# Sums of squares from ScalarE's accumulator, another tile order in the first norm, three tiles kept as residuals, and a last norm in two passes

**Profile.** How to read it: one execution, slowest core, us unless ns; L and a number is a source line. 1 busy time by engine, 2 the same in 40 slices (tenths; PEclk the granted TensorE clock), 3 DMA queues, 4 the chain that set the end, 5 groups by cost and what they waited for, 6 DMA issues and landing times.

```text
span 849.6 us, 13224 instructions; the slowest of 8 cores (838.6 to 849.6 us)
## 1 busy us (share of the span) xinstructions
PE 760.9 (90%) x4404; PEld 396.6 (47%) x4404; DVE 502.8 (59%) x780; ACT 345.9 (41%) x597; POOL 246.3 (29%) x317
## 2 busy tenths in 40 slices
PE   2586798968888988999999899999999999999992
PEld 1333345434343544444444345766666644444441
DVE  7597889899955667853374575222222245666565
ACT  3469575757538337644534623211111102111211
POOL 5523522453213233220333011111100024433443
PEclk9999798889989999999999899999999999999996
DMA  6997640646386458253457822999944062232212
GB/s 176 188 178 144 189 159 26 174 87 186 100 185 161 101 121 174 94 129 80 99 119 128 188 81 87 212 184 190 181 76 76 4 227 96 100 117 85 100 50 75
DMA packets 49874, 108.81 MB, mean 128 GB/s; under 512 B 7432, under 2 KB 25608, under 8 KB 49296
## 3 DMA queue, kind: packets, MB, share of 16 engines
q0 software_dynamic: 11456, 39.59, 28.8%
q1 hardware_dynamic: 33024, 63.53, 24.0%
q10 hardware_dynamic: 5328, 4.85, 1.7%
HBM read 114.99 MB, written 32.61 MB: 174 GB/s over the span
## 4 chain that ended last, share of the span: by engine, by line
PE 60%; DVE 14%; issue 8%; ACT 7%; DMA 7%; POOL 2%; SPq 1%; DVEq 0%; ACTq 0%; POOLq 0%
PE ps L949 35%; PE ps L1136 9%; PE ps L774 5%; PE ps L821 4%; PE ps L787 3%; DMA h_d<-s_X 3%; DMA s_wgu<-wgu 3%; ACT s_dres L1553 2%; DVE s_bst L1586 2%; PE ps L797 1%; DVE s_dres L2052 1%; DVE s_dres L2038 1%; DVE s_X L1630 1%; DVE s_U L1677 1%; DVE s_qB L1696 1%
## 5 line engine op out<-in xcount | busy, mean ns | idle before, releaser
L949 PE MATMUL ps<-s_hT,s_wgu 128*128 128x512 bf16 (+3 forms) x1760 | 323.5, 345 | 10.9 <-DMA s_wgu<-wgu 8.2
L949 PEld LDWEIGHTS ps<-s_hT,s_wgu 128*128 128x128 bf16 x1760 | 173.7, 99 | 151.8 <-issue 26.5
L1136 PE MATMUL ps<-s_wd,s_gT 128*128 128x512 bf16 x704 | 152.3, 379 | 1.0 <-DVE s_gT L1831 1.0
L1395 ACT ACTIVATE s_stmp<-ps 128x512 f32<-128x512 f32 (+3 forms) x110 | 56.6, 514 | 160.5 <-PE ps L949 149.3
L1831 DVE TENSOR_TENSOR s_gT<-s_stmp,ps 128x346 bf16<-128x346 f32 (+3 forms) x73 | 38.9, 533 | 130.7 <-PE ps L949 130.7
L1136 PEld LDWEIGHTS ps<-s_wd,s_gT 128*128 128x128 bf16 x704 | 68.7, 98 | 84.2 <-issue 1.6
L774 PE MATMUL ps<-s_hT,s_win 128*128 128x512 bf16 (+1 forms) x448 | 94.0, 364 | 0.6 <-ACT s_ess L1260 0.6
L1553 ACT ACTIVATE s_dres<-s_dres,s_rs 128x512 f32<-128x512 f32 (+1 forms) x34 | 25.8, 806 | 140.8 <-POOL s_rs L752 140.8
L630 POOL DMA_DIRECT2D s_wgu<-wgu x50 | 28.4, 567 | 179.9 <-PE ps L949 135.0
L1831 DVE TENSOR_TENSOR s_gst<-s_stmp,ps 128x512 bf16<-128x512 f32 x37 | 25.3, 684 | 83.8 <-ACT s_stmp L1395 43.6
L787 PE MATMUL ps<-s_win,s_hT 128*128 128x512 bf16 x256 | 66.2, 412 | 0.2 <-DVE s_qB L1696 0.2
(11 more groups left out here) (188 smaller groups left out, 980.3 us busy)
## 6 DMA issues: line engine op xcount, KB each, us to landing
s_wgu<-wgu POOLq DMA_DIRECT2D x50, 512.0 KB, 7.8
s_dres<-h_d SPq DMA_DIRECT2D x16, 512.0 KB, 4.2
y_p<-s_dres SPq DMA_DIRECT2D x32, 256.0 KB, 2.3
s_X<-xp SPq DMA_DIRECT2D x14, 512.0 KB, 5.2
h_d<-s_X SPq DMA_DIRECT2D x14, 512.0 KB, 3.6
h_d<-s_Rr SPq DMA_DIRECT2D x14, 512.0 KB, 5.3
s_Rr<-h_d SPq DMA_DIRECT2D x12, 512.0 KB, 5.2
s_wd<-wd POOLq DMA_DIRECT2D x11, 512.0 KB, 15.0
```

The costliest lines, as they stand in the source:

```text
L949: m = e.matmul(ps[:, b, 0:N], lhsT=wgu[:, x, g, k, :], rhs=hT[:, k, c0:c0 + N], start=(k == 0), stop=(k == 7))
L1136: t = e.matmul(ps[0:P, b, :], lhsT=gT[:, f, c0:c0 + P], rhs=wd[:, f, 512 * half:512 * half + 512], start=(f == 0), stop=(f == NF - 1))
L1395: e.activation(out=stmp[:, 0:N], in_=ps[:, M.bank("gu", f, t, 0), 0:N], func=AF.Silu).then_inc(*up("act_done", "ev", "gu", f, t, 0))
```

**Starting point.**

| what | value |
|---|---|
| median of 3 runs | 853.95 us (850.92 to 855.48) |
| the profiled execution | 851.18 us, span of its slowest core 849.6 us |
| TensorE, VectorE, ScalarE, GpSimd busy | 760.9, 502.8, 345.9, 246.3 us |
| 0 to 20 us: TensorE, VectorE, ScalarE busy | 5.18, 15.36, 7.80 us |
| 20 to 40 us | 9.61, 10.24, 8.90 us |
| 40 to 60 us | 16.49, 19.44, 15.26 us |
| 60 to 160 us | 83.84, 84.56, 66.25 us |
| 160 to 300 us | 121.44, 108.92, 83.34 us |
| 300 to 420 us | 114.93, 73.79, 65.78 us |
| 500 to 800 us | 298.95, 118.43, 58.48 us |
| TensorE waits for the cast of a normed tile | 28.5 us in 9 waits, longest 6.5 us |

**Computes.**

```python
hp = _layer_norm(jnp.concatenate([meta, x_prompt], axis=1), ln_in_g, ln_in_b)   # 16 meta rows, then 2048
hs = _layer_norm(x_sample, ln_in_g, ln_in_b)
# layer
proj = h @ w_in                    # x-branch | gate | q | k | v | output gate | forget low rank
y_lru = rg_lru(causal_conv(x_lru)) * gelu(g_lru)
o, s = gla_chunks(q, k, v, log_a)                                 # 4 heads, dv = 128
o = o * rsqrt(mean(o * o, -1) + 1e-6)                             # per head
y_gla = (o * gn_g) * silu(g_gla)
mix = concat(y_lru, y_gla) @ w_out
h = layer_norm(alpha * h + mix, ln1_g, ln1_b)
h = layer_norm(alpha * h + (silu(h @ wg) * (h @ wu)) @ wd, ln2_g, ln2_b)
```

**Change tried.** The first norm takes its tiles in the order 1, 2, 3, 4, 0; the transposes of tiles 1 to 4 come first on TensorE, and tile 0's stands behind the first projection. Tiles 1 to 3 are normed in the three residual buffers and stay there for `mix`: their stores and reloads go. The store of tiles 4 and 0, and with them the loads of x tiles 5 to 7, wait for the first convolution (`us`, 0). All copies into `hT` are ScalarE's. The squares are four instructions of one head each, with `accum_out`; VectorE adds only the epsilon. In the last norm VectorE does all elementwise work, in two passes, where ScalarE normalised, and GpSimd and VectorE each had a half of scale and shift. Some filler products and weight loads move, and one small ScalarE instruction stands ahead of all.

```diff
+    XO = [1, 2, 3, 4, 0] + list(range(5, 17))
     def xslot(t):
-        return (0, 1, 2, 3, 4)[t] if t < 5 else (0, 1, 4)[(t - 5) % 3] if t < 11 else (t - 11) % 2
+        return (0, 2, 3, 5, 1)[t] if t < 5 else (0, 1, 4)[(t - 5) % 3] if t < 11 else (t - 11) % 2
...
-    def on_act(L, t):
-        return L == 1 or t >= 5 or t % 2 == 0
...
# sync_prog
-        for t in range(5):
-            spill_h(t)
-            if t < 2:
-                load_x(t_of(1, t))
-        load_x(t_of(1, 2))
+        w.wait_ge(*at("us", 0))
+        spill_h(4)
+        spill_h(0)
+        load_x(5)
+        load_x(6)
+        load_x(7)
         spill_h(5)
...
-        load_r(0)
         spill_h(8)
         load_x(11)
-        load_r(1)
-        load_r(2)
         load_vb(0, 1)
...
# pe_prog
-        for t in range(5):
+        for t in XO[:4]:
             T(0, t)
...
                 proj(wx[c], 0, 128, hc, ps[:, b, :], "xl", n, c)
+                if (n, c) == (0, 0):
+                    T(0, 0)
+                    w.wait_ge(*at("ev", "T", 0, 0))
+                    b = room("as")
+                    lowrank(small, b, 32, "as")
...
# act_prog, square(g)
-            e.activation(out=osh[:, :, 0:128], in_=ps[:, M.bank("o", g), :].rearrange("p (h v) -> p h v", v=128), func=AF.Square,
-                         scale=128.0 ** -0.5).then_inc(*up("act_done", "osq", g))
+            for h in range(4):
+                t = e.activation(out=osh[:, h, 0:128], in_=ps[:, M.bank("o", g), 128 * h:128 * h + 128], func=AF.Square,
+                                 scale=128.0 ** -0.5, accum_out=ssq[:, g % 2, h:h + 1])
+            t.then_inc(*up("act_done", "osq", g))
...
# dve_prog, rsum(g)
-            e.tensor_reduce(out=ssq[:, g % 2, :], in_=osh[:, :, 0:129], axis=mybir.AxisListType.X, op=ALU.add).then_inc(*up("dve_done", "ssq", g))
+            e.tensor_scalar(out=rms[:, g % 2, :], in0=ssq[:, g % 2, :], scalar1=RMS_EPS, scalar2=None, op0=ALU.add).then_inc(
+                *up("dve_done", "ssq", g))
...
# dve_prog, first norm
-        for t in range(6):
-            if t < 5:
-                stats(0, t)
-            if t >= 1:
-                fin(0, t - 1)
-            if t >= 3 and not on_act(0, t - 2):
-                evT(0, t - 2)
+        for i in range(6):
+            if i < 5:
+                stats(0, XO[i])
+            if i >= 1:
+                fin(0, XO[i - 1])
...
# dve_prog, last norm
-            h1 = slice(512, 1024)
-            w.wait_ge(*at("nm2", ix, 1))
-            e.tensor_tensor(out=t[:, h1], in0=t[:, h1], in1=g2[:P, h1], op=ALU.mult).then_inc(*up("dve_done", "yg1", ix))
-            w.wait_ge(*at("yg1", ix))
-            e.tensor_tensor(out=t[:, h1], in0=t[:, h1], in1=b2[:P, h1], op=ALU.add).then_inc(*up("dve_done", "y", ix, 1))
+            w.wait_ge(*at("st2", ix))
+            for half in range(2):
+                cs = slice(512 * half, 512 * half + 512)
+                e.scalar_tensor_tensor(out=t[:, cs], in0=t[:, cs], scalar=mv[:P, x, 0:1], in1=g2[:P, cs], op0=ALU.subtract,
+                                       op1=ALU.mult).then_inc(*up("dve_done", "yg", ix, half))
+            w.wait_ge(*at("rd2", ix))
+            for half in range(2):
+                cs = slice(512 * half, 512 * half + 512)
+                w.wait_ge(*at("yg", ix, half))
+                e.scalar_tensor_tensor(out=t[:, cs], in0=t[:, cs], scalar=rs[:P, x, 0:1], in1=b2[:P, cs], op0=ALU.mult,
+                                       op1=ALU.add).then_inc(*up("dve_done", "y", ix, half))
```

More of the change, by code:

```diff
@@ L29 @@
 SEMS = ("ld_pv ld_id ld_tri ld_gw ld_w0 ld_w1 ld_w2 ld_w3 ld_w4 ld_w5 ld_w6 ld_w7 ld_wo ld_g0 ld_g2 "
-        "ld_x0 ld_x1 ld_x2 ld_x3 ld_x4 ld_r0 ld_r1 ld_r2 sp_h0 sp_h1 sp_h2 sp_h3 sp_h4 sp_r0 sp_r1 sp_r2 "
+        "ld_x0 ld_x1 ld_x2 ld_x3 ld_x4 ld_x5 ld_r0 ld_r1 ld_r2 sp_h0 sp_h1 sp_h4 sp_r0 sp_r1 sp_r2 "
         "ld_sc ld_sl ld_S0 ld_S1 ld_vb st_vs st_gs st_cv st_cx st_osm st_gp ld_f0 ld_f1 ld_f2 ld_f3 ld_wd st_t0 st_t1 ld_gt "
@@ L161, in build_once @@
     pvec = tile("pvec", [128, NPV], F32)
-    dvec = tile("dvec", [128, 17], F32)
+    dvec = tile("dvec", [128, 18], F32)
     nhalf = tile("nhalf", [128, 1], F32)
@@ L253, in seq @@
         return 16 if n == 0 else 32
+    XO = [1, 2, 3, 4, 0] + list(range(5, 17))
+    XIX = {t: i for i, t in enumerate(XO)}
     def xslot(t):
-        return (0, 1, 2, 3, 4)[t] if t < 5 else (0, 1, 4)[(t - 5) % 3] if t < 11 else (t - 11) % 2
+        return (0, 2, 3, 5, 1)[t] if t < 5 else (0, 1, 4)[(t - 5) % 3] if t < 11 else (t - 11) % 2
     def xtile(t):
         q = xslot(t)
-        s = (X[:, 0, :], X[:, 1, :], Rr[:, 0, :], Rr[:, 1, :], X4[:, 0, :])[q]
+        s = (X[:, 0, :], X[:, 1, :], Rr[:, 0, :], Rr[:, 1, :], X4[:, 0, :], R2[:, :])[q]
         P = 32 if t == 0 else 128
@@ L289, in lnix @@
     def lnix(L, t):
-        return t % 2 if L == 0 else 2 + UIX[t] % 2
+        return XIX[t] % 2 if L == 0 else 2 + UIX[t] % 2
     def lnprev(L, t, k):
         if L == 0:
-            return t - k if t >= k else None
+            return XO[XIX[t] - k] if XIX[t] >= k else None
         i = UIX[t]
@@ L299, in hbuf @@
     def hbuf(L, t):
-        return hb[:, t % 2, :] if L == 0 and t < 5 else hb[:, L, :]
+        return hb[:, XIX[t] % 2, :] if L == 0 and t < 5 else hb[:, L, :]
     def hbprev(L, t):
         if L == 0:
-            return None if t < 2 else (0, t - 2) if t < 5 else (0, 4) if t == 5 else (0, t - 1)
-        return (0, 3) if UIX[t] == 0 else (1, UO[UIX[t] - 1])
-    def on_act(L, t):
-        return L == 1 or t >= 5 or t % 2 == 0
+            i = XIX[t]
+            return None if i < 2 else (0, XO[i - 2]) if i < 5 else (0, XO[i - 1])
+        return (0, 4) if UIX[t] == 0 else (1, UO[UIX[t] - 1])
     def xrows(t):
@@ L337, in llast @@
         return max(LOADS[l], key=lambda ft: FIX[ft])
-    LOADAT = {(2, "start"): (0, 1), (2, "r0"): (2,), (2, "r1"): (3, 4, 5), (2, "x1"): (6, 7), (2, "hl"): (8,), (2, "y0"): (9,),
[1 row of a table removed]
+    LOADAT = {(2, "start"): (0, 1), (2, "u3"): (2,), (2, "r0"): (3,), (2, "r1"): (4, 5), (2, "x1"): (6, 7), (2, "hl"): (8, 9),
[1 row of a table added]
               (3, "start"): (15, 16), (3, "r0"): (17, 18), (3, "r1"): (19, 20), (3, "x1"): (21,), (3, "hl"): (22,),
               (3, "y0"): (23, 24), (3, "y1"): (25, 26), (3, "y2"): (27, 28, 29), (3, "y3"): (30, 31)}
-    FILLAT = {(2, "k"): 0, (2, "w0"): 1, (2, "g2"): 1, (2, "t0"): 1, (2, "kt"): 1, (2, "w1"): 1, (2, "b0"): 1, (2, "a1"): 1, (2, "b1"): 1,
+    FILLAT = {(2, "k"): 0, (2, "w0"): 1, (2, "g2"): 1, (2, "t0"): 1, (2, "kt"): 1, (2, "w1"): 1, (2, "b0"): 1, (2, "b1"): 1, (2, "c1"): 1,
               (2, "a2"): 1, (2, "b2"): 1, (2, "a3"): 1, (2, "gg0"): 1, (2, "gg2"): 1,
@@ L392, in load_r @@
                 w.wait_ge(*at("cast", 1, back))
-            elif q < 2:
-                w.wait_ge(*at("sp", 0, 2 + q))
-                w.wait_ge(*at("cast", 0, 2 + q))
             src = 0 if u == 16 else u + 1
@@ L408, in sync_prog @@
             e.dma_start(out=rows[i][0:128:32, :], in_=lnrow[i]).then_inc(*land("ld_g0", "lnrow", i))
-        for t in range(5):
+        for t in XO[:5]:
             load_x(t)
@@ L588, in rstd @@
             w.wait_ge(*at("st", L, t))
-            if (L, t) == (0, 0):
+            if (L, t) == (0, XO[0]):
                 w.wait_ge(*at("nhalf"))
@@ L601, in pool_prog @@
         w.wait_ge(*at("gw0"))
[L602 to L606, removed]
+        for i in range(5):
+            rstd(0, XO[i])
+            if i < 4:
+                load_win(i)
         e.dma_start(out=tri[:], in_=tri_in).then_inc(*land("ld_tri", "tri"))
@@ L664, in ytk @@
                 w.wait_ge(*at("ytok", g - 2))
-            e.tensor_tensor(out=rms[:, g % 2, :], in0=ssq[:, g % 2, :], in1=nhalf[:, 0:1].to_broadcast([128, 4]), op=ALU.pow).then_inc(
+            e.tensor_tensor(out=rms[:, g % 2, :], in0=rms[:, g % 2, :], in1=nhalf[:, 0:1].to_broadcast([128, 4]), op=ALU.pow).then_inc(
                 *up("pool_done", "rms", g))
@@ L687, in pool_prog @@
             ub(n, 3)
+            load_at(n, "u3")
             if n >= 1:
@@ L703, in pool_prog @@
             load_at(n, "y0")
-            for c in range(4):
+            for c in range(3):
                 hlast(n, c)
-            if n == 3:
-                M.same(("osm", "hl"), ("hl", 3, 3))
             if nx:
@@ L710, in pool_prog @@
             load_at(n, "r2")
+            hlast(n, 3)
+            if n == 3:
+                M.same(("osm", "hl"), ("hl", 3, 3))
+            load_at(n, "h3")
             ytk(4 * n + 1)
@@ L741, in pool_prog @@
             x = ix % 4
-            t = dres[:P, ix % 6, :]
             w.wait_ge(*at("st2", ix))
             if ix >= 4:
-                w.wait_ge(*at("nm2", ix - 4))
+                w.wait_ge(*at("y", ix - 4, 1))
             e.tensor_scalar(out=rs[:P, x, 0:1], in0=mv[:P, x, 1:2], scalar1=LN_EPS, scalar2=None, op0=ALU.add).then_inc(
@@ L750, in pool_prog @@
```

(96 more changed lines are left out.)

**Forecast.** It took the start as VectorE-bound, the mixer as bound by VectorE, ScalarE and TensorE in turn, and the gate, up and down products as TensorE-bound. 3 + 2 + 2 + 3.3, about 10 us, gave 844 us, range 838 to 852.

**Effect.** New time over old: 0.9868, so faster.

The kernel after takes 842.19 us (median of 4 runs, 841.15 to 843.27) against 853.95 us before; the ratio is 0.9868, 95% interval 0.9831 to 0.9906. Some runs are slower, on all cores of one die and at a lower granted clock, like one of before at 921.98 us (with it the median of before is 854.72 us); they are left out of every median, ratio and range in this document. The forecast of 844 us was close in sum, and wrong in most of its terms.

A forecast was written before the change was run, and what follows sets the result against it.

The forecast's parts named there:

- 3 us at the start: Before the first projection: tile 0's two elementwise passes, 1.28 us each, leave VectorE's path, as does a copy into hT; 3 us gained.
- 2 us from the squares: Mixer blocks: 16 reductions become small additions, freeing VectorE of about 8 us; ScalarE pays 11 us in all; 2 us gained.
- 2 us from transfers and waits: Three stores and three reloads of 512 KB and prolonged cast waits go: perhaps 2 us, partly taken back by later tile loads.
- 3.3 us at the end: Behind the last statistics: four passes of about 0.65 us, some 2.8 us, replace a chain ending after 6.1 us; 3.3 us gained.
- nothing on other engines counts in the down products except behind the last one: Gate, up and down products: bound by TensorE, so gains on other engines count only behind the last product.
- the way to a slower kernel: Tile 5 late behind the convolution, or ScalarE's 11 us on blocks 0 and 1: 8 to 15 us lost, near 858 us; slower 0.06.

**Why the prediction was right in the sum and wrong in its terms.**

The time fell by about 12 us to 842.2 us (ratio 0.9868). **The main cause is the last norm in two passes on VectorE.** Put alone into the kernel before, it gave 840.7 us and the same ratio. It shortened the stretch from the last down matmul to the end from 16.2 us to 8.1 us, and to 7.7 us with the whole change. All else that the change does came out about even: 18.7 us lost in block 0 against 21.3 us won in the start, the later blocks and the gate and up products (medians over the cores; the measured time is that of the slowest core, so its fall is not their exact sum).

That the forecast of 844 us, about 10 us gained, came out is luck. Its four terms, 3 us at the start, 2 us from the squares, 2 us from transfers and waits and 3.3 us at the end, were in truth 1.9 us, 0 to 3 us, a loss of 18.7 us and 8.5 us, and some 18 us won in block 2 and in the gate and up products were in no term.

- *The end, forecast 3.3 us: measured 8.5 us.* The step that failed is that nothing on other engines counts in the down products except behind the last one, so that only the last tile's own chain shrinks. That chain did shrink by 3.4 us. The other 5.1 us were a queue: VectorE, waiting for ScalarE inside each tile, held a tile for 9.2 to 9.5 us against TensorE's 9.5 us, and had a 16-row tile in ninth place which cost TensorE 2.6 us and VectorE 9.75 us. It came to the last sum 5.2 us after TensorE had made it. With the small tile put first and the old norm kept, the last stretch was 11.1 us; with the new norm VectorE holds a tile for about 6.2 us and waits 3.26 us for TensorE on the last one.
- *Transfers and waits for a cast, forecast 2 us won less something: measured a loss of 18.7 us in block 0.* This was the step that was wrong in sign. Dropping three stores and three reloads was isolated by no run, and nothing of it is to be seen: with the new wait taken out, blocks 0 and 1 took 79.6 and 85.6 us, before 79.3 and 85.0 us. The new wait for the first convolution moved the landing of tile 5, the first x tile loaded inside block 0, to 74 us. The wait held back a 64 KB store until 41 us; that store took 14.7 us while weights were under way, and the 512 KB load into the same buffer came only then and took 18.2 us. VectorE stood still for 17.68 us, and through it GpSimd and TensorE (15.2 us). Taking out that one wait gave 824.0 us, ratio 0.9668 to the kernel before; the load was then issued 23 us earlier. The prediction named this as the way to a slower kernel, at 8 to 15 us lost; it came, larger, and the time fell all the same because of terms that it did not have.
- *Moved weight loads and filler products, not in the sum: 7.5 us in block 2.* I passed over them as rearrangement. Before, on core 7, TensorE waited 8.0 us for FFN weights in block 2, three times, and the work behind each wait ran slowed. With the old places put back into the new kernel block 2 took 126.7 us against 119.2 us and the whole 848.3 us.
- *The transpose of tile 10 one product later, not in the sum: 5.1 us won, 5.7 us when it was put back.* The same step failed here: in the gate and up products, too, another engine counted. The move ends a 3.4 us wait of TensorE for a cast on ScalarE and the slow matmuls behind it. Put back, the stretch from block 3 to the down products took 346.3 us against 340.6 us and the whole 848.0 us. Its wait was among the 28.5 us of waits for casts in the kernel before; I had the sum and did not ask where the largest ones stood.
- *The squares, forecast 2 us: not resolved, 0 to 3 us.* With one square and the reduction put back the kernel took 844.1 us, with an interval that overlaps that of the change. Block 1 took 1.3 us more and block 2 1.8 us more, about as much as executions of one and the same block differ by (2.0 and 1.8 us). ScalarE pays less than forecast: 1.1 us for four squares with their accumulator reads, not 1.3 us.
- *The start, forecast 3 us: measured 1.9 us.* VectorE has one tile less ahead of the first products, but the first tile is now a full one, and VectorE's first elementwise pass starts 0.73 us later (11.01 against 10.28 us). The rest of the difference was not followed up.

About 5 of block 2's 12.9 us are attributed to nothing: loads and fillers gave 7.5 us. Up to 4 us of them can be scatter between executions, up to 1.8 us the squares; the dropped transfers were not isolated.

The slowed matmuls are TensorE's clock. This is core 7 of the kernel before, by windows (window, its length, TensorE busy, weight loads, VectorE, ScalarE, GpSimd, then granted clock, DMA share, GB/s), at a wait for FFN weights that ends at 272.7 us:

```profile
267.00:272.70 5.70, 2.80 (x13) 1.09 (x12) 4.35 (x9) 5.12 (x8) 3.90 (x5) 1.00 0.83 164
272.70:277.70 5.00, 4.98 (x16) 1.97 (x17) 0.25 (x1) 0.00 (x0) 0.70 (x1) 0.66 0.89 170
277.70:282.00 4.30, 4.30 (x32) 2.39 (x31) 1.49 (x4) 1.58 (x3) 0.65 (x1) 1.00 0.43 69
```

After 2.92 us of idling the granted clock is 0.66 over the next 5 us, a mix of 1.2 and 2.4 GHz, and 16 matmuls take 5.30 instead of 3.62 us. So a wait of 2.9 us cost 4.6 us. A wait of 1.14 us for the same weights in the kernel after was followed by 16 matmuls in 3.61 us, so that one cost only its own length. The Trainium skill, page "TensorE: Matmul & The Clock Gate", section "What's actually happening", has an idle TensorE fall back to 1.2 GHz, half its clock; the trace agrees.

**What to carry to other kernels.**

Where one engine feeds another, compare how long each holds an item, and look for the item that is cheap for the feeder only: a consumer at nearly the same pace hardly catches up (here 0.25 us of 7 us per tile), and the lag is paid at the end. Before a transfer is put behind a later event, add the time that it takes under the load of that moment (18.2 us here for a 512 KB load whose median over the kernel before was 5.2 us) and find which in-order engine stands on it. A wait of TensorE can cost more than its length (4.6 us for 2.9 us here), so a list of its waits by place, not by sum, says what moving one instruction can bring.

**What the runs showed of the hardware that was not expected.**

VectorE's two passes over 512 fp32 columns in the old last norm took 1.16 and 1.57 us, with GpSimd at the same kind of pass on the other half of the tile (1.26 and 1.52 us). This is GpSimd's timeline at the last tile of the kernel before:

```profile
843.52 1.26 POOL L758 TENSOR_TENSOR s_dres<-s_dres,s_g 128x512 f32<-128x512 f32 x1 [1.05 <-ACT s_dres L1553]
844.93 1.52 POOL L760 TENSOR_TENSOR s_dres<-s_dres,s_b 128x512 f32<-128x512 f32 x1
```

VectorE's passes on the same tile start at 844.18 and 845.44 us and take 1.15 and 1.56 us. So each ends 0.55 us after GpSimd's beside it (845.33 after 844.78 us, 847.00 after 846.45 us). With GpSimd's half gone, VectorE's passes of that size, fused with a scalar, took about 0.75 us each (two in 1.44 us). The Trainium skill, page "VectorE: DVE Perf Modes", section "The TRN2 errata — SBUF-src ops pay a fixed extra latency per instruction", gives (N+151)/0.96 ns for an fp32 `tensor_tensor`, 691 ns at 512; the trace does not agree where GpSimd works on the other half, and no such pass ran without it; the fused passes at 0.75 us come near. That the two engines slow each other was seen here side by side, and not isolated by a run.
